# ScalarE's activation tables loaded by hand, ahead of the copies between two functions

## The chip, the cores and the metric

The kernel runs on one core of a Trainium2 chip. The metric is the device time of one execution in microseconds; the median of three runs before the change is 2151.17 us (2148.63 to 2153.15). The profile is of a single execution of its own.

## What is computed

Two layers of a hybrid decoder run on 256 prompt tokens and 8 sample tokens (264 columns). Each layer normalises its input, projects it, runs four mixers side by side, merges them by sigmoid gates, and adds a channel mixer with 128 x 128 experts, of which each token and head takes 16.

```
xn = rms_norm(x, ln1_g); p = xn @ w_in
y  = rwkv7(p) | hgrn2(p) | retention(p) | mlstm(p)      # four mixers
x  = x + (sum_m sigmoid(gate_m) * (y_m @ w_branch_m)) @ w_out
q  = rms_norm(x, ln2_g) @ peer_w_q                       # 8 heads, two halves
s1, i1 = top_k(q_a . keys_a, 16); s2, i2 = top_k(q_b . keys_b, 16)
top, j = top_k(s1[:, None] + s2[None, :], 16)            # 256 candidates
e = i1[j // 16] * 128 + i2[j % 16]                       # expert numbers
x = x + sum_e softmax(top)_e * gelu(xn . U[e]) * V[e]
```

ScalarE evaluates the functions in this: Exp, Ln, Sqrt, Sigmoid, Silu, Gelu, Tanh. It also copies results out of PSUM (`ACT.Copy`, `Identity`, `Square`, `Relu`, which the diff calls functions of any table).

## The kernel before

Channels lie on the 128 partitions, tokens on the free axis. TensorE multiplies 128 x 128 weight tiles into eight PSUM banks; SyncE's queue (SP) streams the weights into a ring of four slots; semaphores written out by hand order everything. Each engine has one program, and within an engine all is done in the order of the code: what stands behind a waiting instruction waits too.

Input projection (32 column tiles, L611): banks 0 and 1 in turn; ScalarE's `column_tile` (L1213) copies a tile out and frees its bank. Between the tiles ScalarE takes the HGRN functions: Sigmoids (L1223, L1224), Silu (L1225), Ln (L1231), Exp (L1234, L1235). VectorE's HGRN chain begins with L1655, which needs the Silu; it feeds head sums on TensorE (L620) that stand between the tiles.

RWKV low rank: Tanh and Sigmoid (L1270, L1271), small products (L699 to L706), four Sigmoids (L1277, L1278), two copies of the gate product (L1280) that free banks 6 and 7 for TensorE's gate tiles (L676), then Ln and Exp (L1286, L1287) of a norm, whose products are L706 and L712.

After the chunked RWKV scan come retention and mLSTM (`causal`), with small functions between. Then the samples: ScalarE copies two vectors (L1360, L1361), TensorE transposes all sample vectors (L904, L905), ScalarE copies them out (L1363, L1364), SP sends them through a scratch in HBM, and VectorE updates the sample states from there (from L1898). Gates, variances (Ln, Exp) and the output projection follow. `root` (L1178) takes the square roots of the norms.

Routing and experts: the scores of 8 heads lie in token rows; VectorE finds the top 16 in six pieces per group of two heads, handed out over the slot loop: `cand_positions` ends with the positions (L2070), `decode` (L2076) waits for ScalarE's copy of them (L1393, `positions_out`), `finish` (L2093) waits for the exponentials (L1398). The first group is done ahead of the loop: ScalarE copies its positions at query tile 5 and takes its exponentials at query tile 6 (L1421, L1423). The slot loop (s = 0 to 255: two token tiles of 128 tokens, and 128 slots, a head and a rank, for each) runs on four engines: POOL gathers one row of U and V for each of the 128 tokens (L1555, into four places in the ring and four in the arena), VectorE takes the dot product with xn (L2124), ScalarE the Gelu (L1445), the weight (L1446) and its diagonal (L1447), and TensorE adds the weighted rows (L1030), which frees the row. TensorE does products of densely used experts between (L1059 upwards, L1111 downwards). At s = 2, 17, 31, 45, 59, 73 and 87 ScalarE runs `numerators` (copy of positions, negation, two Exp) for the next group, at s = 178 for the samples.

In the kernel before no table load is written: each stands directly in front of the first activation that needs another table than the one loaded, behind the copies that the code has ahead of it.

Of the kernel before, what the change touches and what calls it, by code (L numbers as in the profile page):

```python
# [82 lines left out]


HG, RW, RT, ML = 0, 8, 16, 24

ACT_STEPS = ("hv", "hg", "ln", "eb", "ket", "vx", "proj", "lr", "r0", "kk", "e", "sv0", "vpad", "bv", "r2", "conv", "em", "dt", "sv", "svt", "og", "ysq", "it0", "it1")

# [82 lines left out]
def build(nc, A, O):  # L171

    with ExitStack() as ctx:
# [55 lines left out]
        def V(name, i=0, n=1):  # L229
            return par[:, PAR[name][0] + i:PAR[name][0] + i + n]  # L230
# [156 lines left out]
        def S(name):  # L387
            return once[name] if name in once else sems[name]
# [777 lines left out]
        @block.scalar  # L1166
        def _(e):
            own = Own(e, "act_own")
            act = e.activation

            def bank(b, n=N, lo=0, p0=0, p1=P):
                return ps[p0:p1, b, lo:lo + n]

            def eps(i):
                a = CONST_AT["eps"][0]
                return const[:, a + i:a + i + 1]

            def root(k, to):  # L1178
                e.wait_ge(S("pe_ss"), k)
                act(to, bank(7 if k % 2 else 2), ACT.Sqrt, bias=eps(0), scale=1.0 / D).then_inc(S("act_norm"), 1)  # L1180
# [18 lines left out]
            e.wait_ge(S("dve_lb"), 1)  # L1199
            own(act(lb_all[:, :], lb_all[:, :], ACT.Exp))  # L1200
            e.sem_inc(S("act_lb"), 1)
            for l in range(L):
                own.clear()
                if l:
# [2 lines left out]
                if l:  # L1207
                    for b in range(2):
                        e.sem_inc(bank_free[b], 1)
                root(2 * l + 1, rstd)  # L1210
                e.wait_ge(S("act_const"), 16)

                def column_tile(t, dst):  # L1213
# [8 lines left out]
                e.wait_ge(S("dve_xn"), 2 * KT * l + KT)  # L1222
                act(sgn[:, :, :], proj[:, HG + 2:HG + 4, :], ACT.Sigmoid, scale=-1.0).then_inc(S("act_step"), 1)  # L1223
                own(act(proj[:, HG + 2:HG + 4, :], proj[:, HG + 2:HG + 4, :], ACT.Sigmoid))  # L1224
                act(proj[:, HG:HG + 2, :], proj[:, HG:HG + 2, :], ACT.Silu).then_inc(S("act_step"), 1)  # L1225

                for t in range(8, 32):
                    column_tile(t, proj[:, t, :])
                    if t == 8:
                        e.wait_ge(S("dve_hg"), 1)  # L1230
                        act(lnf, proj[:, HG + 2:HG + 4, 0:SEQ], ACT.Ln).then_inc(S("act_step"), 1)  # L1231
                    if t == 10:
                        e.wait_ge(S("dve_hb"), 1)
                        act(eb, bcum, ACT.Exp)  # L1234
                        act(lnf, lnf, ACT.Exp).then_inc(S("act_step"), 1)  # L1235
                    if t == 14:
                        e.wait_ge(S("pe_step"), step("pe_ket"))
                        act(ket.rearrange("p a b -> p (a b)"), bank(7, 512), ACT.Copy).then_inc(S("act_step"), 1)
                    if t == 20:
                        e.wait_ge(S("pe_step"), step("pe_vt"))  # L1240
                        e.wait_ge(S("pool_hy"), SUB - 1)
                        for tt in range(TT):
                            src = bank(7, 256, 256 * tt).rearrange("p (h v) -> p h v", v=HD)
                            for c in range(NSUB // TT):
                                i = act(vexp[:, tt, :, c, :], src, ACT.Copy, scale=C("group")[:, c:c + 1])
                        i.then_inc(S("act_step"), 1)
                    if t == 26:
                        e.wait_ge(S("dve_hs"), NSUB)
                        e.dma_start(O["p_hg"][bass.ds(l, 1)].rearrange("a p (b c) -> p (a b) c", b=PR), hst[:, :, NSUB - 1, :]).then_inc(S("sp_fin"), 16)
# [26 lines left out]
                for pr in range(PR):  # L1276
                    act(loga[:, pr, :], bank(2 + pr), ACT.Sigmoid, bias=V("w0", pr))  # L1277
                    act(aa[:, pr, :], bank(4 + pr), ACT.Sigmoid, bias=V("a0", pr)).then_inc(S("act_wa"), 1)  # L1278
                for pr in range(PR):
                    act(gg[:, pr, :], bank(6 + pr), ACT.Copy).then_inc(S("act_wag"), 1)  # L1280
                e.wait_ge(S("act_wag"), 2)
# [2 lines left out]
                e.wait_ge(S("pe_step"), step("pe_kk"))  # L1284
                e.wait_ge(S("dve_kk2"), 2)
                own(act(t1[:, :, :], t1[:, :, :], ACT.Ln))  # L1286
                act(t1[:, :, :], t1[:, :, :], ACT.Exp, scale=-0.5).then_inc(S("act_step"), 1)  # L1287
                gate_tiles(RWKV_GATES // 2, (6, 7))
                e.wait_ge(S("dve_cum"), 1)
# [39 lines left out]
                    e.sem_inc(bank_free[b], 1)  # L1329
                e.wait_ge(S("dve_r1"), 1)  # L1330
                own(act(rows[0:4, 3, :], rows[0:4, 2, :], ACT.Exp, scale=-1.0))
                act(rows[0:4, 3, :], rows[0:4, 3, :], ACT.Ln, bias=const[0:4, CONST_AT["eps"][0] + 3:CONST_AT["eps"][0] + 4]).then_inc(S("act_step"), 1)
                gate_tiles(2, (6, 7))
                e.wait_ge(S("dve_cv"), 1)
                for t in range(4):
                    dst, src = (qr, kq)[t // 2][:, t % 2, :], cv[:, t, :]
                    act(dst[:, 0:SEQ], src[:, 0:SEQ], ACT.Silu, bias=V("cb", t))
                    act(dst[:, SEQ:N], src[:, SEQ:288].rearrange("p (b j) -> p b j", j=4)[:, :, 3], ACT.Silu, bias=V("cb", t)).then_inc(S("act_silu"), 1)

                act(out_conv[:, :, 0, :], cpad[:, :, SEQ:SEQ + 3], ACT.Copy)  # L1340
                for t in range(4):
                    i = act(out_conv[:, t, 1:NS + 1, :], cpad[:, t, SEQ + 3:].rearrange("p (b j) -> p b j", j=4)[:, :, 1:4], ACT.Copy)
# [11 lines left out]
                for b in (2, 3):  # L1354
                    e.sem_inc(bank_free[b], 1)
                gate_tiles(1, (7, 7))

                e.wait_ge(S("dve_sv"), 1)
                e.wait_ge(S("sp_dfin"), 48)
# [5 lines left out]

                act(proj[:, HG + 6:HG + 8, :], proj[:, HG + 6:HG + 8, :], ACT.Silu)
                act(proj[:, RT + 6:RT + 8, :], proj[:, RT + 6:RT + 8, :], ACT.Silu)
                act(proj[:, HG:HG + 6, :], proj[:, HG:HG + 6, :], ACT.Sigmoid)
                gate_tiles(1)
                act(side, side, ACT.Sigmoid)  # L1370
# [3 lines left out]
                e.wait_ge(S("dve_yc"), 1)  # L1374
                act(rs8[:, :, :], yy[:, :, :], ACT.Square).then_inc(S("act_step"), 1)
                gate_tiles(GATES_AT[3])
                for t in range(8):
                    e.wait_ge(S("pe_var"), t + 1)
                    act(fg8[:, t, :], bank(VAR_BANKS[t]), ACT.Ln, bias=eps(1 if t < 2 else 2)).then_inc(S("act_var"), 1)
                e.wait_ge(S("act_var"), 8)  # L1380
                act(fg8[:, :, :], fg8[:, :, :], ACT.Exp, scale=-0.5).then_inc(S("act_var"), 1)
                for b in BRANCH_BANKS:
                    e.sem_inc(bank_free[b], 1)
                gate_tiles(32 - EARLY_GATES - sum(GATES_AT))
                for kt in range(KT):
                    e.wait_ge(S("dve_x"), kt + 1)
                    with_gain(l, kt, V("ln2", kt))
                root(2 * l + 2, rstd)

                def positions_out(n, p1=P, nh=GH):  # L1390
                    e.wait_ge(S("dve_top"), n)
# [7 lines left out]
                    i.then_inc(S("act_top"), 1)  # L1399

                def numerators(n, p1=P, nh=GH):
                    positions_out(n, p1, nh)
                    exponentials(p1, nh)

                e.wait_ge(S("dve_qz"), 1)
                for o in range(KT + 1):
                    if PLAIN_TILES <= o < KT:
                        e.wait_ge(S("pe_wq"), o + 1)
                        act(qpe[:, o, :], bank(6 + o % 2, SEQ), ACT.Copy).then_inc(S("q_out"), 1)
                        own_cols = qz[:, o, :].rearrange("p (b h) -> p b h", h=PH)[:, :, o]  # L1410
                        act(own_cols, bank(6 + o % 2, NS, SEQ), ACT.Copy).then_inc(S("q_out"), 1)
                        if o % 2:
                            e.sem_inc(w_free[o // 2], 1)
                    if o and o % 2 == 0:
                        b = o // 2 - 1
                        e.wait_ge(S("pe_ps"), o)
                        for c in range(2):
                            i = act(sc0[:, 4 * b + c:4 * b + 4:2, :], bank(2 * (b % 2) + c, 256).rearrange("p (h k) -> p h k", k=P), ACT.Copy)
                        i.then_inc(S("act_ps"), 1)
                    if o == KT - 3:  # L1420
                        positions_out(1)  # L1421
                    if o == KT - 2:
                        exponentials()  # L1423
                def rows_out(tt):

                    e.wait_ge(S("pe_xt"), tt + 1)
                    for g in range(2):
                        i = act(xtok[:, tt, g * 512:g * 512 + 512], bank(6 - 2 * tt + g, 512), ACT.Copy)
                    i.then_inc(S("act_xt"), 1)
# [57 lines left out]
                for s in range(TT * P):  # L1487
# [24 lines left out]
                    gelu(s % SLOT, s + (SLOT if s >= samples else 0), gate_w[:, tt, n:n + 1])  # L1512
                    if s == samples + 2:
                        sums_out(2, 2)
                sums_out(1, 3)
                e.sem_inc(arrive, 1)
            root(2 * L + 1, rstd)
# [828 lines left out]
```

## Time and profile before

| | |
|---|---|
| timed runs, median of three | 2151.17 us |
| profiled execution | 2156.98 us |
| its span, first to last instruction | 2154.9 us |
| mean granted TensorE clock | 0.983 |
| VectorE busy | 1418.0 us, 66% |
| ScalarE busy | 861.5 us, 40% |
| GpSimd busy | 771.7 us, 36% |
| DMA | 568.77 MB, mean 264 GB/s |

An engine's busy share is an average over stages with different limits; the rows below are from single stages. In a timeline row the numbers are the start and the length in us, then engine, line and operation, output and input, the count of merged instructions, and in brackets the idle time before it and what ended it.

### The profile page before, as it was taken

Reading aid. Unit: us, or ns where it says so; the run is one execution under the profiler, and the core shown is the slowest. Engines: PE = TensorE matmul, PEld = TensorE weight load, DVE = VectorE, ACT = ScalarE, POOL = GpSimd, SP = SyncE. Lnnn points to the kernel's source line nnn. Section 1 sums busy time; section 2 is a strip of 40 time slices with the busy share of each in tenths; the row PEclk is TensorE's granted clock in tenths of the full one; section 3 lists DMA queues with packets and bytes.
Section 4 is the critical chain, followed back from the end, with each engine's and each line's share of the span. In section 5 each row is a group of like instructions: output and inputs, shape, how many; then the busy total and the mean of one; then the engine's idle time right before and its main releaser. Section 6 shows DMA issues by size and latency. Waiting matters only on the chain.

```text
span 2154.9 us, 38184 instructions
## 1 busy us (share of the span) xinstructions
PE 2012.0 (93%) x13140; PEld 1227.2 (57%) x13140; DVE 1418.0 (66%) x3429; ACT 861.5 (40%) x2484; POOL 771.7 (36%) x658
## 2 busy tenths in 40 slices
PE   7999999999999788999899998999999998889997
PEld 6877777864444223454478777888544432234444
DVE  3325565589998998545442354755998989965545
ACT  2211322155455775333332203222555468743332
POOL 0400000036555776455322000000555557755552
PEclk9999999999999999999999999999999999999998
DMA  7330333669999999999753212446899999999995
GB/s 286 117 118 2 122 129 112 252 238 329 334 353 384 360 354 358 368 377 391 320 191 119 98 37 89 150 140 229 307 322 372 358 382 357 362 383 392 369 381 216
DMA packets 121547, 568.77 MB, mean 264 GB/s; under 512 B 42504, under 2 KB 44712, under 8 KB 61864
## 3 DMA queue, kind: packets, MB, share of 16 engines
q0 software_dynamic: 76032, 389.07, 47.7%
q1 hardware_dynamic: 43648, 174.07, 22.2%
q10 hardware_dynamic: 1696, 3.45, 0.4%
q8 instruction: 95, 1.56, 0.3%
q14 instruction: 76, 0.62, 0.1%
HBM read 724.58 MB, written 6.58 MB: 339 GB/s over the span
## 4 chain that ended last, share of the span: by engine, by line
PE 58%; DVE 21%; issue 9%; DMA 6%; ACT 4%; POOL 1%; SPq 0%; another core or an unknown queue 0%; DVEq 0%; ACTq 0%; POOLq 0%
PE ps L1030 12%; PE ps L1111 11%; PE ps L611 10%; PE ps L676 6%; DVE arena L2124 5%; DMA arena<-in_uv,arena 4%; PE ps L1059 3%; PE ps L943 3%; PE ps L957 3%; PE ps L982 2%; DMA ring<-in_uv,arena 2%; DVE arena L2149 1%; DVE arena L2017 1%; DVE arena L2008 1%; DVE arena L2007 1%
## 5 line engine op out<-in xcount | busy, mean ns | idle before, releaser
L1555 POOL DMA_INDIRECT arena<-in_uv,arena x264 | 350.2, 1326 | 260.8 <-PE ps L1030 211.7
L1555 POOL DMA_INDIRECT ring<-in_uv,arena x264 | 329.3, 1247 | 244.8 <-PE ps L1030 191.6
L2124 DVE SCALAR_TENSOR_TENSOR arena<-arena 128x1024 bf16<-128x1024 f32 x264 | 319.8, 1224 | 120.5 <-DMA arena<-in_uv,arena 113.9
L2124 DVE SCALAR_TENSOR_TENSOR arena<-ring,arena 128x1024 bf16<-128x1024 f32 x264 | 320.2, 1224 | 117.0 <-DMA ring<-in_uv,arena 111.0
L1030 PE MATMUL ps<-arena 64*64 64x512 f32 x2112 | 293.5, 628 | 43.0 <-ACT arena L1447 42.6
L1030 PE MATMUL ps<-ring,arena 64*64 64x512 f32 x2112 | 288.8, 619 | 35.1 <-ACT arena L1447 32.7
L1445 ACT ACTIVATE arena<-arena 128x1 f32<-128x1 f32 x528 | 105.9, 201 | 508.2 <-DVE arena L2124 507.5
L1545 POOL COPY arena<-arena 128x8 uint32 (+1 forms) x66 | 42.0, 636 | 694.3 <-DVEq L2091 693.9
L1111 PEld LDWEIGHTS ps<-hold,ub 128*128 128x128 f32 x1024 | 180.0, 189 | 160.2 <-issue 142.8
L1111 PE MATMUL ps<-hold,ub 128*128 128x256 f32 x1024 | 268.1, 397 | 0.0
L676 PE MATMUL ps<-xn,ring 128*128 128x264 f32 x1024 | 244.6, 397 | 5.0 <-ACTq L1283 3.0
L676 PEld LDWEIGHTS ps<-xn,ring 128*128 128x128 f32 x1024 | 196.3, 194 | 41.1 <-issue 6.2
L1059 PEld LDWEIGHTS ps<-xn,ub 128*128 128x128 f32 x768 | 134.9, 191 | 133.9 <-issue 121.3
L1059 PE MATMUL ps<-xn,ub 128*128 128x256 f32 x768 | 207.2, 402 | 0.0
L611 PE MATMUL ps<-xn,ring 128*128 128x264 f32 x896 | 207.1, 390 | 0.0
L1447 ACT ACTIVATE arena<-const,arena 128x64 f32<-128x64 f32 x528 | 183.7, 348 | 17.2
L611 PEld LDWEIGHTS ps<-xn,ring 128*128 128x128 f32 x896 | 171.1, 192 | 33.8 <-issue 5.2
L1446 ACT ACTIVATE arena<-arena 128x1 f32<-128x1 f32 x528 | 155.6, 295 | 17.1
L1030 PEld LDWEIGHTS ps<-arena 64*64 64x64 f32 x2112 | 56.1, 133 | 132.8 <-issue 132.5
L1030 PEld LDWEIGHTS ps<-ring,arena 64*64 64x64 f32 x2112 | 56.1, 132 | 119.7 <-issue 119.6
L1216 ACT ACTIVATE arena<-ps 128x264 f32<-128x264 f32 x60 | 23.7, 395 | 208.4 <-PE ps L611 208.3
L1264 ACT ACTIVATE arena<-ps 128x264 f32<-128x264 f32 x50 | 19.5, 389 | 178.9 <-PE ps L676 178.6
(452 smaller groups left out, 2416.5 us busy)
## 6 DMA issues: line engine op xcount, KB each, us to landing
ring<-in_w SPq DMA_DIRECT2D x84, 1024.0 KB, 5.0
ub<-in_uv SPq DMA_DIRECT2D x64, 512.0 KB, 7.8
ub<-in_ud SPq DMA_DIRECT2D x48, 512.0 KB, 7.6
hold<-in_ud SPq DMA_DIRECT2D x16, 512.0 KB, 6.2
ring<-in_uv,arena POOLq DMA_INDIRECT x264, 9.2
arena<-in_uv,arena POOLq DMA_INDIRECT x264, 9.5
ub<-in_w SPq DMA_DIRECT2D x4, 1024.0 KB, 11.1
hold<-in_st SPq DMA_DIRECT2D x2, 2048.0 KB
```

The costliest lines, as they stand in the source:

```text
L611: m = mm(bank(b), w, xg[:, kt, :] if t < PLAIN_TILES else xn[:, kt, :], start=kt == 0, stop=kt == KT - 1)
L676: m = mm(bank(b), ring[:, j, at:at + P], xn[:, kt, :], start=kt == 0, stop=kt == KT - 1)
L943: m = mm(bank(b), ring[:, j, at:at + P], yy[:, 2 * m_ + k, :], start=k == 0, stop=k == 1)
L957: m = mm(bank(6 + o % 2), ring[:, j, at:at + P], src[:, kt, :], start=kt == 0, stop=kt == KT - 1)
L1030: m = mm(ps[chunk(q ^ half), SUM_BANK[tt] + half, :], dg[chunk(q), k, :], row(k)[chunk(q), D + 512 * half:D + 512 * half + 512], start=Fal ...
L1059: m = mm(bank(4 + j % 4, SEQ), u[:, kt * P:kt * P + P], xn[:, kt, 0:SEQ], start=kt == 0, stop=kt == KT - 1)
L1111: m = mm(bank(4 + dt // 2, SEQ, SEQ * (dt % 2)), ub[:, j % UB, dt * P:dt * P + P], hd[:, j, :], start=False, stop=False, skip_group_check= ...
L1445: own(act(hge[:, k:k + 1], hid[:, k:k + 1], ACT.Gelu))
L1446: own(act(hgg[:, k:k + 1], hge[:, k:k + 1], ACT.Copy, scale=gate))
L1447: act(dg[:, k, :], C("channel"), ACT.Copy, scale=hgg[:, k:k + 1]).then_inc(dg_full[k], 1)
L1555: e.indirect_dma_start(out=row(k), out_offset=None, in_=A["uv"], in_offset=bass.IndirectOffsetOnAxis(ap=ix[:, par, k:k + 1], axis=0), **sk ...
L2124: stt(prod[:, n % 2, :], u, 1.0, xtok[:, tt, :], ALU.mult, ALU.mult, accum_out=hid[:, k:k + 1]).then_inc(S("dve_hid"), 1)
```

## The change

`table(name)` writes a load of a named table and remembers it; `act` checks that the function belongs to the loaded table. The loads stand behind the last use of the table before, and so in front of the copies and waits up to the next function. In `numerators` the Exp load stands ahead of the copy of the positions and the Gelu load directly behind the exponentials. The first load stands at the head of ScalarE's program.

```diff
+ACT_TABLES = dict(exp_and_others=(ACT.Exp, ACT.Tanh, ACT.Abs), sigmoid_and_others=(ACT.Sigmoid, ACT.Tanh, ACT.Abs), sqrt_and_others=(ACT.Sqrt,),
+                  natural_log=(ACT.Ln,), gelu_and_others=(ACT.Gelu,), silu_and_others=(ACT.Silu,))
+ANY_TABLE = (ACT.Copy, ACT.Identity, ACT.Square, ACT.Relu)
...
-            act = e.activation
+            loaded = [None]
+            def table(name):
+                e.preload_act_table_set(name)
+                loaded[0] = name
+            def act(out, in_, func, **kw):
+                assert func in ANY_TABLE or func in ACT_TABLES[loaded[0]], (func, loaded[0])
+                return e.activation(out, in_, func, **kw)
+            table("exp_and_others")
...
             e.sem_inc(S("act_lb"), 1)
+            table("sqrt_and_others")
...
                 root(2 * l + 1, rstd)
+                table("sigmoid_and_others")
...
                 own(act(proj[:, HG + 2:HG + 4, :], proj[:, HG + 2:HG + 4, :], ACT.Sigmoid))
+                table("silu_and_others")
                 act(proj[:, HG:HG + 2, :], proj[:, HG:HG + 2, :], ACT.Silu).then_inc(S("act_step"), 1)
+                table("natural_log")
                 for t in range(8, 32):
                     column_tile(t, proj[:, t, :])
                     if t == 8:
                         e.wait_ge(S("dve_hg"), 1)
                         act(lnf, proj[:, HG + 2:HG + 4, 0:SEQ], ACT.Ln).then_inc(S("act_step"), 1)
+                        table("exp_and_others")
                     if t == 10:
                         e.wait_ge(S("dve_hb"), 1)
                         act(eb, bcum, ACT.Exp)
                         act(lnf, lnf, ACT.Exp).then_inc(S("act_step"), 1)
+                        table("sigmoid_and_others")
...
                     act(aa[:, pr, :], bank(4 + pr), ACT.Sigmoid, bias=V("a0", pr)).then_inc(S("act_wa"), 1)
+                table("natural_log")
                 for pr in range(PR):
                     act(gg[:, pr, :], bank(6 + pr), ACT.Copy).then_inc(S("act_wag"), 1)
...
                 own(act(t1[:, :, :], t1[:, :, :], ACT.Ln))
+                table("exp_and_others")
...
                 own(act(rows[0:4, 3, :], rows[0:4, 2, :], ACT.Exp, scale=-1.0))
+                table("natural_log")
                 act(rows[0:4, 3, :], rows[0:4, 3, :], ACT.Ln, bias=const[0:4, CONST_AT["eps"][0] + 3:CONST_AT["eps"][0] + 4]).then_inc(S("act_step"), 1)
+                table("silu_and_others")
                 gate_tiles(2, (6, 7))
...
+                table("exp_and_others")
                 act(out_conv[:, :, 0, :], cpad[:, :, SEQ:SEQ + 3], ACT.Copy)
...
                 gate_tiles(1, (7, 7))
+                table("silu_and_others")
                 e.wait_ge(S("dve_sv"), 1)
                 e.wait_ge(S("sp_dfin"), 48)
...
+                table("sigmoid_and_others")
                 act(proj[:, HG:HG + 6, :], proj[:, HG:HG + 6, :], ACT.Sigmoid)
...
                 gate_tiles(GATES_AT[3])
+                table("natural_log")
...
+                table("exp_and_others")
                 e.wait_ge(S("act_var"), 8)
...
+                table("sigmoid_and_others")
                 gate_tiles(32 - EARLY_GATES - sum(GATES_AT))
+                table("sqrt_and_others")
...
                 root(2 * l + 2, rstd)
+                table("exp_and_others")
...
                 def numerators(n, p1=P, nh=GH):
+                    table("exp_and_others")
                     positions_out(n, p1, nh)
                     exponentials(p1, nh)
+                    table("gelu_and_others")
...
                     if o == KT - 2:
                         exponentials()
+                        table("gelu_and_others")
...
+                table("sqrt_and_others")
                 sums_out(1, 3)
```

## Rows read from the trace of the kernel before

**Rows 1.** Page, part 1: engine, busy us, share of the span, instructions.
```profile
PE 2012.0 (93%) x13140; PEld 1227.2 (57%) x13140; DVE 1418.0 (66%) x3429; ACT 861.5 (40%) x2484; POOL 771.7 (36%) x658
```

**Rows 2.** ScalarE's groups: line, operation, count, busy us, mean ns, idle before.
```profile
L1398 ACT ACT_TABLE_LOAD x18 | 23.1, 1283 | 0.3
```

**Rows 3.** Timelines of ScalarE and TensorE, the start; then DMA issues.
```profile
9.82 1.28 ACT L1188 ACT_TABLE_LOAD   x1 [9.82 <-DVE xn L1590]
11.12 3.35 ACT L1188 ACTIVATE arena<-x,par 128x264 f32<-128x264 f32 x8
11.69 5.30 PE L611 MATMUL ps<-arena,ub 128*128 128x264 f32 x16 [11.69 <-ACT arena L1188]
...
ub<-in_w SPq DMA_DIRECT2D x2, 1024.0 KB, 9.1
```

**Rows 4.** Timelines of ScalarE, VectorE and TensorE, HGRN of layer 0.
```profile
46.03 1.28 ACT L1223 ACT_TABLE_LOAD   x1
50.49 0.42 DVE L1655 TENSOR_SCALAR arena<-arena,lb 128x264 f32<-128x264 f32 x1 [4.70 <-ACT arena L1225]
53.85 1.12 PE L620 MATMUL ps<-arena,const 128*128 128x512 f32 x2 [1.23 <-DVE arena L1663]
59.29 1.07 PE L620 MATMUL ps<-arena,const 128*128 128x480 f32 x2 [0.76 <-DVE arena L1679]
```

**Rows 5.** Timelines of ScalarE and TensorE, the gate product of layer 0.
```profile
161.14 0.49 ACT L1278 ACTIVATE arena<-ps,par 128x264 f32<-128x264 f32 x1
161.50 0.69 ACT L1280 ACTIVATE arena<-ps 128x264 f32<-128x264 f32 x2
162.39 7.38 PE L676 MATMUL ps<-xn,ring 128*128 128x264 f32 x32 [1.50 <-ACTq L1283]
169.95 1.13 PE L712 MATMUL ps<-arena,const 128*128 128x264 f32 x4 [0.18 <-DVEq L1732]
```

**Rows 6.** Timelines of TensorE and ScalarE, the sample vectors of both layers.
```profile
285.24 0.28 PE L904 MATMUL ps<-const,arena 128*96 128x128 f32 x1 [0.99 <-ACT arena L1361]
1346.58 0.22 ACT L1360 ACTIVATE arena<-arena 128x16 f32<-128x16 f32 x1 [0.27 <-DMA out_p_n<-arena]
```

**Rows 7.** Timelines of VectorE and ScalarE: the scores, and one routing event.
```profile
447.19 0.19 DVE L2093 TENSOR_REDUCE arena<-arena 128x2 f32<-128x32 f32 x1 [1.98 <-ACT arena L1398]
...
498.36 0.35 ACT L1447 ACTIVATE arena<-const,arena 128x64 f32<-128x64 f32 x1
498.61 1.04 ACT L1393 ACTIVATE arena<-arena 128x1024 bf16<-128x1024 uint32 x1
499.68 0.69 DVE L2076 TENSOR_TENSOR arena<-arena 128x1024 bf16<-128x1024 bf16 x1 [0.78 <-ACT arena L1393]
```

**Rows 8.** Waits, 458 to 700 us (total, times, longest); VectorE's timeline.
```profile
PE ps L1030 <- ACT arena L1447: 6.4, 7, 2.4
DVE arena L2076 <- ACT arena L1393: 5.4, 7, 0.8
DVE arena L2124 <- DMA arena<-in_uv,arena: 3.3, 4, 1.7
...
602.23 0.69 DVE L2076 TENSOR_TENSOR arena<-arena 128x1024 bf16<-128x1024 bf16 x1 [0.78 <-ACT arena L1393]
632.66 1.23 DVE L2124 SCALAR_TENSOR_TENSOR arena<-ring,arena 128x1024 bf16<-128x1024 f32 x1 [0.21 <-DVE arena L2070]
635.82 0.69 DVE L2076 TENSOR_TENSOR arena<-arena 128x1024 bf16<-128x1024 bf16 x1 [0.78 <-ACT arena L1393]
```

**Rows 9.** VectorE's row waits: slot 17 (timeline); slots 45, 59, 87 of layer 1 (waits).
```profile
503.23 1.23 DVE L2124 SCALAR_TENSOR_TENSOR arena<-ring,arena 128x1024 bf16<-128x1024 f32 x1 [0.86 <-DMA ring<-in_uv,arena]
...
DVE arena L2124 <- DMA arena<-in_uv,arena: 1.8, 2, 1.1
...
DVE arena L2124 <- DMA arena<-in_uv,arena: 1.4, 3, 0.9
...
DVE arena L2124 <- DMA ring<-in_uv,arena: 2.9, 3, 1.4
```

## The prediction

> **What bounds the kernel now.** I read the page first: TensorE is busy 93% of the span, ScalarE 40% [rows 1]. So ScalarE's own work costs nothing by itself; what counts is whom it keeps waiting. The second view is the list of ScalarE's groups: a table load takes 1283 ns wherever it stands, and 18 of the 72 loads are those ahead of the routing exponentials [rows 2]. The change adds no load and drops none: I count 2 plus 35 per layer in the diff, and the groups of before sum to the same 72. Every load only moves forward in ScalarE's queue, past copies and waits. So for each load I ask two things, in the timelines around it: does it now fall into idle time (then whoever waited for the activation behind it gains up to 1.28 us), and which copy stands behind it now (then whoever waits for that copy loses as much).
>
> The third view is the waits of the routing stage, 458 to 700 us. Seven times per layer VectorE waits 0.78 us for the copy of the positions (L1393) and TensorE waits for ScalarE, while VectorE waits only 3.3 us for rows that land in the arena [rows 8]. Between two such events VectorE is without any wait but one of 0.2 us: from 602.23 to 635.82 it works in order through 14 dot products and one group of routing, 33.59 us from event to event [rows 8]. So VectorE paces this stage.
>
> **Places where a load falls into idle time.**
> Start: the load at 9.82 stands behind the wait for x; the eight scaled copies start 0.02 us after its end, and TensorE's first product waits for the first of them until 11.69 [rows 3]. Loaded ahead, the copies start at about 9.85: -1.27 us, and TensorE works without a wait from there to 52.6, so it carries. Its bounds: the two weight blocks of tiles 0 to 3 land 9.1 us after their issue by the median [rows 3]; with the issue at 2.2 the first would be in by 11.3 at worst, and 0.4 of the gain would be left. Tile 0 needs only the first of the two, and they come one after the other, so I take the full gain.
> HGRN: the Sigmoid load at 46.03 moves in front of the tile copies, into idle time. VectorE's L1655 waits 4.70 us for the Silu behind it, and TensorE then waits 1.23 us and 0.76 us for VectorE [rows 4]. The chain ScalarE to VectorE to TensorE moves by 1.28; the second wait keeps TensorE tied to it. Layer 1 shows two such waits as well. 2 x -1.28 = -2.56. The Ln load now precedes tile 8's copy, but as everything ahead of it is 1.28 earlier, the copy ends when it did.
> Scores: the Exp load of the first routing group moves to behind the root, in idle time. VectorE waits 1.98 us for those exponentials at 447.19 [rows 7], so it gets 1.28 back; twice -1.28 = -2.56.
> No effect, since either the load stood in idle time already or nobody waits: Sigmoid ahead of L1271, Silu ahead of L1337 (TensorE runs gate tiles beside it), Exp ahead of L1347, both square-root loads ahead of the norms, the first Gelu load, and all loads with nothing between old and new place (Silu at L1225, Exp at L1287, Sigmoid at L1368, Ln and Exp of the variances).
>
> **Places where a load now holds up a copy.**
> RWKV low rank: the Ln load moves between the Sigmoids (the last ends at 161.63) and the two copies of the gate product (from 161.50, since activations back to back overlap by about 0.1). They free banks 6 and 7, for which TensorE waits 1.50 us until 162.39 already [rows 5]. The copies start at 162.95 instead, +1.45; TensorE gives back the 0.18 us that it waits for VectorE ahead of L712 [rows 5]: +1.27 per layer, 2.54. The Ln itself starts when it did, as ScalarE has no idle time there to put the load in.
> Sample vectors: the Silu load moves ahead of the two copies L1360 and L1361. In layer 0 ScalarE goes from the gate tile to them without a pause, and TensorE's transposes wait 0.99 us for them [rows 6]; the scratch transfer on SP's queue and VectorE's state update, on which the end hangs too, follow. +1.30. In layer 1 the copies wait 0.27 us for an output transfer first [rows 6], which the load covers: +1.03. Together 2.33.
>
> **Routing events.** Seven times per layer (slots 2, 17, 31, 45, 59, 73, 87) ScalarE ends the weight of one slot, copies the positions, negates, loads Exp, takes two exponentials, loads Gelu. It never idles there: at 498.61 the copy starts while L1447 ends at 498.71 [rows 7]. With the Exp load in front, the copy can start only at 498.71 + 0.02 + 1.28 = 500.01: +1.40. ScalarE's total is unchanged, so its next weights come when they did (0.1 later). But VectorE's L2076 stands in order behind the wait for the copy, at 499.68 after 0.78 us of waiting [rows 7], and all later dot products behind it. So each event costs the pacing engine +1.40 unless VectorE would have waited for rows of weights soon after. Bounds per event: 0 (such a wait of over 1.40 follows, or TensorE is the slower one) and 1.40. The rows decide event by event.
> Slot 2: no wait until the next event: +1.40 in both layers, 2.80 (this eats the gain at the scores).
> Layer 0, slot 17: a row is awaited for 0.86 us at 503.23 [rows 9], +0.54. Slots 31, 45, 59, 73: busy throughout, 4 x 1.40 = 5.60. Slot 87: all the 3.3 us of row waits [rows 8] fall behind it, 0.
> Layer 1, slots 17, 31 and 73: busy, 3 x 1.40 = 4.20. Slots 45 and 59: 1.8 and 1.4 us of row waits follow [rows 9], 0. Slot 87: 2.9 us [rows 9], 0.
> The eighth event per layer (samples, slot 178) lies where TensorE's down projection paces and VectorE waits for rows at most dots: 0; up to 1.40 if not.
>
> **Sum.** -1.27 - 2.56 - 2.56 + 2.54 + 2.33 + 2.80 + 0.54 + 5.60 + 4.20 = +11.62 us. It is made against the profiled execution, 2156.98 us (span 2154.9 and 2.1 around it), which is 5.8 above the median 2151.17 of the three timed runs; I lay it on the median: 2162.8 us.
>
> The trace shows a load as one row of 1.28 us with the next activation 0.02 us behind it [rows 3], and the terms above go by that. The Trainium skill (ScalarE: Activation LUTs, section What ACT_TABLE_LOAD costs) adds a drain of about 1.38 us to each switch, 2.66 us in all. By that every gain and every delay would about double, and the sum would be an estimated +26 us. The trace does not bear it out.
>
> **Rivals.**
> TensorE paces the routing. For it: the page's 93% [rows 1]. Against it: it waits for ScalarE seven times in this stretch [rows 8], as an engine does that is tied to these events. Then the events and the score gain are worth nothing: -1.27 - 2.56 + 2.54 + 2.33 = +1.04, 2152.2 us.
> Nothing is absorbed. Rows are fetched when TensorE frees their slots, so if VectorE's delay reaches TensorE in full, row waits move along and stay. All 14 events then cost 1.40: 19.60 in place of 13.14, +18.1, 2169.3 us. Against it: within one event's time TensorE is ahead of the delay, as its next weight comes on time.
> Faster: a load holds up only activations that need a table, and copies go on beside it. Then the copies at the gate product, the sample vectors and the positions are not delayed, and only the three gains stay: -1.27 - 2.56 - 2.56 = -6.4, 2144.8 us. It decides from the first load in front of a waiting copy, the Ln load at 161.6. For it: no row of before has a plain copy directly behind a load except the first eight, and those began only at its end [rows 3]; against it: exactly that row.
> The loads land where they were, put in front of the first use again: 2151.2 us.
>
> **How the numbers follow.** The forecast has 0.68, nothing absorbed 0.12, TensorE pacing 0.12, copies beside loads 0.05, loads unmoved 0.03. About 0.2% (4.3 us) is what a measurement of this kernel can tell from no change. The forecast and the full price are slower, 0.80; TensorE pacing and unmoved loads lie within 0.2%, 0.15; faster 0.05. The range 2152 to 2168 holds the forecast with half its events lost, TensorE pacing at its low edge, and the lower half of the full price; copies beside loads, unmoved loads and the rest of the full price, some 0.15 to 0.2, stay out.
>
> **What would show it.** In the profile after: 72 loads of 1283 ns; TensorE's first product near 10.4; VectorE's wait for the Silu 1.28 earlier; at the gate product TensorE's wait for ScalarE near 2.9 us instead of 1.50, ahead of the sample transposes near 2.3 instead of 0.99; VectorE's wait for L1393 near 2.2 us in place of 0.78 at each event, and the distance between events near 35.0 in place of 33.6 where no row wait falls. Row waits between events should shrink. The prediction is wrong if those distances stay at 33.6 (then TensorE paces, or the copies pass the loads), or if the down projection begins as early as before although the events are longer.

## The result, and the profile after

The changed kernel takes 2166.71 us (median of 6 runs, 2163.03 to 2175.13), the kernel before 2151.91 in the same session (6 runs, 2148.63 to 2153.41): a ratio of 1.0068 with a 95% interval of 1.0048 to 1.0088, so 10 to 19 us slower. The forecast was slower, 2162.8 us, 2152 to 2168. In one later session two of the 23 runs of before took 3890 and 4109 us; they are slow runs, and no ratio below counts them.

The two profiled executions lie only 6.66 us apart (2156.98 and 2163.64): that of before is slower than all its timed runs, that of after at the fast end of its own. The stages are therefore compared one by one below, with the profiles of all the kernels: a load is called late where it stands in the old place, early where it stands ahead of the copies or in idle time.

The page of the profile after, the engines (busy us, share, instructions) and the group of the table loads (busy us, mean ns, idle before), beside [rows 1, 2]:

```profile
PE 2006.9 (93%) x13140; PEld 1226.8 (57%) x13140; DVE 1416.8 (66%) x3429; ACT 863.3 (40%) x2484; POOL 753.5 (35%) x658
...
L1177 ACT ACT_TABLE_LOAD x72 | 92.4, 1283 | 2.1 <-PEq L2352 0.8
```

Still 72 loads of 1283 ns, and no engine is busy for even 2 us longer. The page hides the change; it shows in waits. In the kernels with hand-written loads every activation has the line of one helper (L1183, L1186 in a few) and every load L1177, so one goes by tile and time; TensorE's lines are 4 to 7 higher than before, VectorE's 35 to 42.

The timelines of the profile after: the start, HGRN, the gate product and the sample vectors of layer 0 (start us, us, engine, line, what; in brackets the idle time ahead and what ended it):

```profile
0.76 1.28 ACT L1177 ACT_TABLE_LOAD   x1 [0.76 <-PEq L2352]
9.96 3.35 ACT L1183 ACTIVATE arena<-x,par 128x264 f32<-128x264 f32 x8 [7.91 <-DVE xn L1628]
10.52 6.29 PE L615 MATMUL ps<-arena,ub 128*128 128x264 f32 x16 [10.52 <-ACT arena L1183]
...
53.23 3.72 PE L615 MATMUL ps<-xn,ring 128*128 128x264 f32 x16
57.72 1.07 PE L624 MATMUL ps<-arena,const 128*128 128x480 f32 x2 [0.77 <-DVE arena L1717]
...
156.80 1.28 ACT L1177 ACT_TABLE_LOAD   x1
158.09 0.67 ACT L1183 ACTIVATE arena<-ps 128x264 f32<-128x264 f32 x2
158.96 9.02 PE L680 MATMUL ps<-xn,ring 128*128 128x264 f32 x32 [2.92 <-ACTq L1306]
...
284.13 0.29 PE L908 MATMUL ps<-const,arena 128*96 128x128 f32 x1 [2.29 <-ACT arena L1183]
```

Against [rows 3 to 6]: the first load has left the path; TensorE's first wait in HGRN (1.23) is gone; the wait at the gate product has grown from 1.50 to 2.92, as the load now stands ahead of the two copies; the wait ahead of the sample transposes from 0.99 to 2.29. What the prediction did not have is the 9.02 us for the 32 matmuls that took 7.38 before.

One routing event, the starts of VectorE's L2114 at two later events, and the waits of 458 to 700 us (total, times, longest), beside [rows 7, 8]:

```profile
495.10 0.35 ACT L1183 ACTIVATE arena<-const,arena 128x64 f32<-128x64 f32 x1
495.46 1.28 ACT L1177 ACT_TABLE_LOAD   x1
496.76 1.69 ACT L1183 ACTIVATE arena<-arena 128x1024 bf16<-128x1024 uint32 x4
497.85 0.69 DVE L2114 TENSOR_TENSOR arena<-arena 128x1024 bf16<-128x1024 bf16 x1 [2.20 <-ACT arena L1183]
...
603.68 0.69 DVE L2114 TENSOR_TENSOR arena<-arena 128x1024 bf16<-128x1024 bf16 x1 [2.20 <-ACT arena L1183]
638.68 0.69 DVE L2114 TENSOR_TENSOR arena<-arena 128x1024 bf16<-128x1024 bf16 x1 [2.20 <-ACT arena L1183]
...
DVE arena L2114 <- ACT arena L1183: 15.4, 7, 2.2
PE ps L1034 <- ACT arena L1183: 13.6, 13, 2.1
```

VectorE waits 2.20 us for the positions instead of 0.78, the distance between these two events is 35.00 us instead of 33.59, and the 3.3 us of waits for rows by DMA are gone from the list of waits. TensorE's waits for ScalarE have doubled; which of the two engines paces, the first experiment decides.

### The profile page after: what moved, and what is told of

It is laid out like the page before. It is cut to its first block, busy times and chain, and to the rows that moved or that the text cites. A ratio compares the mean times of both kernels' runs of the same rounds, so it can differ in the third digit from the quotient of the medians.

```text
span 2161.5 us, 38184 instructions
## 1 busy us (share of the span) xinstructions
PE 2006.9 (93%) x13140; PEld 1226.8 (57%) x13140; DVE 1416.8 (66%) x3429; ACT 863.3 (40%) x2484; POOL 753.5 (35%) x658
## 4 chain that ended last, share of the span: by engine, by line
PE 57%; DVE 23%; issue 10%; ACT 5%; DMA 4%; POOL 1%; another core or an unknown queue 0%; DVEq 0%; SPq 0%; ACTq 0%; POOLq 0%
PE ps L1115 12%; PE ps L1034 10%; PE ps L615 10%; PE ps L680 8%; DVE arena L2162 6%; ACT arena L1183 3%; PE ps L947 3%; PE ps L961 3%; DMA ring<-in_uv,arena 3%; PE ps L986 2%; ACT L1177 1%; DMA arena<-in_uv,arena 1%; DVE arena L2187 1%; DVE arena L2055 1%; DVE arena L2046 1%
## 5 line engine op out<-in xcount | busy, mean ns | idle before, releaser
L1183 ACT ACTIVATE arena<-arena 128x1 f32<-128x1 f32 (+4 forms) x1180 | 325.7, 280 | 571.7 <-DVE arena L2162 537.6
L1593 POOL DMA_INDIRECT arena<-in_uv,arena x264 | 338.0, 1280 | 273.8 <-PE ps L1034 227.4
L1034 PE MATMUL ps<-ring,arena 64*64 64x512 f32 x2112 | 287.0, 616 | 44.0 <-ACT arena L1183 41.9
L1183 ACT ACTIVATE arena<-ps 128x264 f32<-128x264 f32 (+3 forms) x270 | 110.7, 438 | 486.7 <-PE ps L615 201.8
L1583 POOL COPY arena<-arena 128x8 uint32 (+1 forms) x66 | 33.5, 508 | 698.1 <-DVEq L2129 697.7
L1183 ACT ACTIVATE arena<-const,arena 128x64 f32<-128x64 f32 (+1 forms) x720 | 243.1, 359 | 17.2
L1177 ACT ACT_TABLE_LOAD x72 | 92.4, 1283 | 2.1 <-PEq L2352 0.8
L1098 PEld LDWEIGHTS ps<-arena 128*32 128x32 f32 x1024 | 20.1, 107 | 103.7 <-issue 103.7
```

What stands on the lines that cost most here:

```text
L1034: m = mm(ps[chunk(q ^ half), SUM_BANK[tt] + half, :], dg[chunk(q), k, :], row(k)[chunk(q), D + 512 * half:D + 512 * half + 512], start=Fal ...
L1177: e.preload_act_table_set(name)
L1183: return e.activation(out, in_, func, **kw)
L1593: e.indirect_dma_start(out=row(k), out_offset=None, in_=A["uv"], in_offset=bass.IndirectOffsetOnAxis(ap=ix[:, par, k:k + 1], axis=0), **sk ...
```

## The experiments

All are compared with runs of before in their own session; a kernel's ratio to before is the figure that carries from session to session, and its interval is some 2.5 to 5 us wide to either side. The runs came in four sessions; later expectations rest on the earlier ones.

**Events alone put back.** Edit in the function of the events (the first group keeps its early load):

```diff
 def numerators(n, p1=P, nh=GH):
-    table("exp_and_others")
     positions_out(n, p1, nh)
-    exponentials(p1, nh)
+    exponentials(p1, nh, True)    # copies, negates, then loads Exp
```

> The changed kernel, with the Exp load of the routing events alone put back behind the copy of the positions and the negation. My theory: VectorE paces the routing and each event with the load ahead of the copy costs it 1.40 us, 13.1 us by the sum of the prediction, 15.9 if slots 45 and 59 of layer 1 pay as well, which their row waits covered in the profile of before. So 2150.4 to 2153.6 us, the distance between events back at 33.6 and VectorE's wait for the copy at 0.78. Rival, TensorE paces the routing: the events cost nothing, and this kernel stays at 2166.7. Rival, the loss sits at the gate product and the sample vectors: it stays within 3 us of 2166.7.

Measured: 2153.45 us (12 runs), before 2154.46, ratio 1.0002 (0.9986 to 1.0018). VectorE's wait is back at 0.78, 5.4 us in seven waits; events lie 33.6 to 34.8 us apart in layer 0. So the events carry 0.66 of the 0.68%, or 14 us (some 8 to 20 with both intervals): both rivals fall.

**Gate product and sample vectors put back, events left early.**

```diff
     act(aa[:, pr, :], bank(4 + pr), ACT.Sigmoid, ...)
-table("natural_log")
 ... # gg copies, waits
+table("natural_log")
 own(act(t1[:, :, :], t1[:, :, :], ACT.Ln))
...
-table("silu_and_others")
 ... # waits, copies into sv, svt, svt2
+table("silu_and_others")
 act(proj[:, HG + 6:HG + 8, :], proj[:, HG + 6:HG + 8, :], ACT.Silu)
```

> The changed kernel, with the Ln load put back behind the copies of the gate product and the Silu load behind the copies of the sample vectors; the events as in the changed kernel. My theory: 4.9 us less than the changed kernel (2.54 and 2.33), 2161.8; TensorE's wait at the gate product back at 1.5 us and ahead of the sample transposes at 1.0. Rival, these two places carry the whole loss: 2152. Rival, TensorE's lead there is used up by a later wait: 2166.7, nothing gained.

Measured: 2159.97 us, ratio 1.0033 (1.0018 to 1.0048), 0.35% or 7.5 us below the changed kernel where 4.9 was expected. The direction is right; with both intervals (some 2 to 13 us) the run cannot tell 7.5 from 4.9, and the next ones take the two places apart.

**All three put back.** Both edits above; only the loads that fell into idle time are early.

> Both edits of the last two runs together: the loads at the start, at HGRN and at the scores stay early, those of the events, the gate product and the sample vectors stand behind the copies again. My theory: only the gains are left, -1.27 - 2.56 - 2.56 = -6.4 against before, 2145.5. Rival, a load written by hand costs something by itself wherever it stands: not below before, 2152 or more. Rival, the early gains are eaten by later waits: 2150 to 2152.

Measured: 2145.88 us (12 runs, 2139.26 to 2151.19), ratio 0.9957 (0.9940 to 0.9974): faster than both kernels, by 9.3 us (5.6 to 12.9) where -6.4 was expected. A hand-written load has no price of its own that eats the gains. Against the kernel with the events alone early, the events are worth 0.76%, or 16 us.

**The load doubled at each event.** One more `table("exp_and_others")` ahead of the copy.

> The changed kernel with a second Exp load (the same table again) behind the first at each of the eight events per layer, ahead of the copy of the positions. My theory, a load is 1.28 us of ScalarE in order and VectorE waits for all of it: the wait for the copy goes from 2.2 to 3.5 us, the distance between events from 35.0 to 36.3, and six events per layer pay, 12 x 1.28 = +15.4 against the changed kernel, 2182; up to +20.5 (2187) if the seventh and eighth event pay too. Rival, TensorE begins to pace or rows are late: less than half of that, below 2174. Rival, a load of a table that is already there is passed over: 2166.7, and no second row of 1.28 us.

Measured: ratio 1.0080 (1.0057 to 1.0104), and the trace has the group `x72 | 92.4, 1283` of the changed kernel: the second load of the same table did not reach the chip, as the last rival had it. It says nothing of the price; as a repeat of the changed kernel it gives that kernel's ratio again, within the intervals.

**The loads of the six places by hand, in the old places.** Only the loads that the prediction gives a cost or a gain go back (start, HGRN's Sigmoid, scores, gate product, sample vectors, events); the loads that it lists under "No effect", the Ln and Exp of HGRN and the Gelu behind the exponentials stay early, although the expectation speaks of every load.

```diff
-table(...)             # the early loads of the six places
+table(...)             # the same, directly ahead of the first use
```

> Every table load written by hand, but each where the automatic one stood: ahead of the first use of its table. My theory: the form of the load costs nothing, so no change against before beyond 2 us, and VectorE's row waits at slots 45 and 59 of layer 1 (distances 35.6 and 35.9 in the profile of before) come back. Rival, a load written by hand has a price of its own, such as a lost overlap of 0.1 us: 72 loads, +3 to +7 us.

Measured: 2155.41 us, ratio 1.0003 (0.9991 to 1.0014). So neither the form nor the loads left early cost anything that can be measured; the loss lies in the six places. In layer 1 the event at slot 59 comes 34.06 us behind that at slot 45, and that at slot 73 another 35.94 us later: of the two distances expected, 35.6 and 35.9, only the second came back.

**That, and the events' load early.** Diff: the first edit, reversed.

> As the last kernel, with one part of the change: the Exp load of the eight events per layer ahead of the copy of the positions. My theory: 13.1 us by the prediction's sum, 16 by the first two pairs of runs with and without it; so 13 to 16 over the kernel with all loads in their old places, and the six distances between the events of a layer 36.1, 35.0, 35.9, 35.0, 35.0, 35.0 again. Rival, the events only cost this because the scores' gain and the shorter stages ahead shift them against the row transfers: under 10 us.

Measured: 2168.23 us, ratio 1.0073 (1.0057 to 1.0090): 0.70% or 15 us for this part alone (some 11 to 19). The distances in layer 0 are 36.13, 35.01, 35.90, 34.94, 35.00, 34.96. The rival (under 10 us without the scores' gain) falls.

**The gate product's load early, alone.** The three gains, with the first half of the second edit reversed.

> The kernel with the three gains alone (2145.5 by its expectation, 2145.9 measured), with the Ln load put ahead of the copies of the gate product again. Theory one, TensorE's wait grows from 1.50 to 2.92 us and nothing else: +2.5 for both layers. Theory two, behind the longer wait TensorE's granted clock falls to the lower level and the 32 matmuls of the gate tiles take 9.0 us in place of 7.38, as in the profiles of the changed kernel: +2.5 and 2 x 1.64, together +5.8, and a mean granted clock about 0.002 lower than without it.

Measured: 2152.50 us, ratio 0.9997 (0.9986 to 1.0008): 0.40% or 8.6 us above the kernel with the three gains, the intervals together leaving some 4 to 13, which leaves out the 2.5 of theory one. The mean granted clock of the runs is 0.9840 against 0.9865. TensorE in windows of 2 us (stretch, length, busy us and matmuls, granted clock, DMA share, GB/s):

```profile
158.00:160.00 2.00, 0.55 (x3) 1.00 0.00 0
160.00:162.00 2.00, 2.00 (x6) 0.51 0.00 0
162.00:164.00 2.00, 2.00 (x7) 0.63 0.00 0
```

Behind the wait the granted clock goes to the lower of its two levels, 1.2 GHz, and six or seven matmuls are done in a stretch that holds eleven at the upper one. So theory two, at about 2.65 us per layer (from the first product of mLSTM's own gate weights, L697, to the transposes at L725: 27.8 to 27.9 us against 25.2 in the same stretch of before).

**Two different tables at each event.** The changed kernel with:

```diff
 def numerators(n, p1=P, nh=GH):
+    table("sqrt_and_others")
     table("exp_and_others")
     positions_out(n, p1, nh)
```

> The run with a doubled load had 72 loads in its trace as before: a second load of the same table did not reach the chip. Here the changed kernel loads another table (square root) and then Exp at each event, so that two loads stand ahead of the copy of the positions. My theory, VectorE paces and waits for all of it: its wait for the copy goes from 2.2 to 3.5 us, the distance between events from 35.0 to 36.3, and six to eight events per layer pay 1.28 each: +15.4 to +20.5 against the changed kernel. Rival, TensorE paces by now or rows are late: less than half of the 15.4.

Measured: 2185.17 us (4 runs), ratio 1.0145 (1.0126 to 1.0165), 0.77% or 16 to 17 us above the changed kernel. Its group of loads, ScalarE and VectorE at the event of slot 31, and the waits of 458 to 700 us:

```profile
L1177 ACT ACT_TABLE_LOAD x88 | 112.9, 1283 | 2.2 <-PEq L2353 0.8
...
535.83 2.57 ACT L1177 ACT_TABLE_LOAD   x2
538.41 1.69 ACT L1183 ACTIVATE arena<-arena 128x1024 bf16<-128x1024 uint32 x4
539.50 0.69 DVE L2115 TENSOR_TENSOR arena<-arena 128x1024 bf16<-128x1024 bf16 x1 [3.49 <-ACT arena L1183]
...
DVE arena L2115 <- ACT arena L1183: 24.4, 7, 3.5
```

16 loads more, and each event pays for its own: (24.4 - 15.4) / 7 = 1.29 us of waiting, and in layer 0 four distances of 36.24 to 36.29 where 34.95 to 35.00 stood; the other two grew by 1.36 and 1.53. VectorE paces with two loads as with one, and TensorE does not take over.

**TensorE's wait at the gate product filled.** The kernel with the gate product's load early, with products that nobody reads:

```diff
     m = mm(bank(pr), C("headsum"), t1[:, pr, :], start=True, stop=True)
 m.then_inc(S("pe_step"), 1)
+e.wait_ge(S("act_wa"), 2)
+for i in range(6):
+    mm(bank(3), C("headsum"), xn[:, i, :], start=True, stop=True)
 gate_tiles(RWKV_GATES // 2, (6, 7))
```

> The kernel with the Ln load early at the gate product alone (2152.5 measured), with six useless products of TensorE (128x264, into a bank that nobody reads any more) inside its wait there, as soon as the four Sigmoids are done; the wait for the copies stays, only less of it is idle. Theory, the clock falls because TensorE stands idle for 2.9 us: with its longest idle stretch under 1.6 us the granted clock stays at the upper level, the 32 matmuls behind it take 7.4 us again in place of 9.07, and 2 x 1.7 of the time comes back, 2149. Rival, the fall comes with the table load or with something else at this place: still 9.07 us, 2152.5 or more.

The trace, TensorE at the gate product of layer 0 in the kernel without the filling and with it:

```profile
159.45 9.07 PE L680 MATMUL ps<-xn,ring 128*128 128x264 f32 x32 [2.92 <-ACTq L1306]
```

```profile
156.46 2.94 PE L714 MATMUL ps<-xn,const 128*128 128x264 f32 x12 [0.80 <-ACT arena L1186]
159.23 7.28 PE L680 MATMUL ps<-xn,ring 128*128 128x264 f32 x32
...
158.00:160.00 2.00, 2.00 (x11) 1.00 0.00 0
160.00:162.00 2.00, 2.00 (x11) 1.00 0.00 0
162.00:164.00 2.00, 2.00 (x11) 1.00 0.00 0
```

With TensorE busy through most of the same load the clock stays up and the 32 matmuls take 7.28 us, in both layers. So it is the idle time that costs the clock, and not the load. The time itself moved less than expected: 2152.25 us, ratio 0.9992 (0.9981 to 1.0004), not told from the 0.9997 without, nor from the 2149 expected. The filling took 2.94 us instead of half of that (each product is two matmuls in the trace), ended 0.65 us after the copies would have let TensorE go on, and left a gain of 1.14 us per layer of the 1.8.

**The sample vectors' load early, alone.** The three gains, with the second half of the second edit reversed.

> The kernel with the three gains alone (2145.9 measured), with the Silu load ahead of the copies of the sample vectors again. By the prediction: 2.33 more, 2148.2, TensorE's wait ahead of the transposes 2.29 in place of 1.0 to 1.5, and all later stages as much later. Theory from the traces so far: the wait of 2.1 us for VectorE behind it, at the state transposes, takes the delay up, and the fall of the granted clock that follows the longer of the two waits moves from there to here: from the gate tiles ahead to the start of the output projection 176 to 178 us in either case, no change, 2146.

Measured: 2145.85 us (7 runs), ratio 0.9968 (0.9951 to 0.9984). That is not told from 0.9957, but the 0.11% between them are 2.4 us, so the runs alone do not tell the 2.33 of the prediction from nothing either. The traces say more. TensorE ahead of the sample transposes and of the state transposes (L918) of layer 0, in the kernel with the three gains, and with the load early:

```profile
281.09 0.29 PE L908 MATMUL ps<-const,arena 128*96 128x128 f32 x1 [1.48 <-ACT arena L1183]
323.15 1.33 PE L918 MATMUL ps<-const,arena 128*128 128x32 f32 x8 [2.06 <-DVE arena L1962]
```

```profile
279.42 0.28 PE L908 MATMUL ps<-const,arena 128*96 128x128 f32 x1 [2.29 <-ACT arena L1183]
...
321.17 1.08 PE L918 MATMUL ps<-const,arena 128*128 128x32 f32 x8
```

The wait of 2.06 us for VectorE at L918 is gone, and with it the lower clock behind it: 0.50 at 324 to 328 us without the edit, 0.52 to 0.63 at 280 to 284 with it. The delay itself is not taken up: the state transposes start 41.9 to 42.1 us behind the sample transposes in layer 0 of seven profiles with the load late, and 41.75 to 42.1 with it early. What is given back is the clock: from the state transposes to the output projection it is 31.07 us where the clock falls once behind them (32.74 in the first of the two shown, where it stays down twice as long) and 29.28 to 29.39 where it does not. In two profiles with the load early (the doubled load and the two tables) the clock of layer 0 did not fall at the sample transposes, and there the wait and the slow stretch behind it are still in place. That with the doubled load, the transposes and windows behind each:

```profile
285.46 0.28 PE L908 MATMUL ps<-const,arena 128*96 128x128 f32 x1 [2.29 <-ACT arena L1183]
327.29 1.08 PE L918 MATMUL ps<-const,arena 128*128 128x32 f32 x8 [1.83 <-DVE arena L1962]
...
286.00:288.00 2.00, 2.00 (x11) 1.00 0.19 53
330.00:332.00 2.00, 2.00 (x6) 0.50 0.00 0
```

Its layer 0 takes 180.3 us from L725 to the output projection, that of the two tables 180.6, where the early load with the fall moved takes 177.2 to 178.9.

**One table set for logarithm and exponential.** The three gains, with the edit:

```diff
-natural_log=(ACT.Ln,)
+natural_log_exp_and_others=(ACT.Ln, ACT.Exp)
...
 own(act(t1[:, :, :], t1[:, :, :], ACT.Ln))
-table("exp_and_others")
 act(t1[:, :, :], t1[:, :, :], ACT.Exp, scale=-0.5)
```

and the same at HGRN, the rows and the variances.

> The kernel with the three gains alone (2145.9 measured), with one table set that has both the logarithm and the exponential in place of two: after each Ln its Exp needs no load, and neither does the Ln behind the Exp of the mLSTM rows, four loads per layer less, 64 in the trace. Theory: a load counts only where someone waits for ScalarE just behind it. At the gate product VectorE waits 4.7 us for the Exp, which comes 1.28 earlier, but TensorE, which paces there, waits only 0.18 us for VectorE: 2 x 0.18. At HGRN, the rows and the variances the load stands in ScalarE's idle time. So 0 to 1 us less, 2145 to 2146, no change that can be measured. Rival, loads cost wherever they stand: 8 x 1.28 = 10 us less, 2135.6. Rival, the activations of the other set are slower: above 2148.

Measured: 64 loads, VectorE's wait for the Exp at the gate product down from 4.73 to 3.44 us, the stretch from L697 to L725 0.42 us shorter per layer; 2146.20 us (8 runs), ratio 0.9957 (0.9941 to 0.9974), that of the kernel with the three gains. Eight loads less, and nothing to measure: each stood where nobody on the path waited for it, but for those 0.42 us.

## Why the prediction was right, and where its steps were not

The sign and the size hold, and the largest term is the one that the prediction named. Step by step:

- **Start, -1.27: right on average.** From the arrival that lets VectorE begin (6.31 before, 6.43 after) to the eight copies it is 4.81 and 3.53 us: -1.28. But TensorE's first 16 matmuls took 5.30 to 6.84 us in the three profiles with the load late and 5.24 to 6.83 in the ten with it early. From that arrival to the first sum of squares (L584 before, L588 after) it is 11.18 us late and 9.90 early by the mean, with 10.5 to 12.1 and 9.2 to 10.8 in single profiles: -1.28, under a spread that is larger.
- **HGRN, -2.56: right where it was worked out.** From the sum of squares to the second wait's end it is 42.47 to 42.49 us in the three profiles with the load late, 41.06 to 41.08 in the ten with it early; in layer 1 40.94 and 39.53. So -1.42 twice. Further on the clock blurs it: up to the gate weights (L693, L697 after) a fall of the clock stands in layer 0 in all three late profiles and in one of the ten early ones, in layer 1 in one of three and in eight of ten.
- **Scores, -2.56.** VectorE's wait fell from 1.98 to 0.70, 2 x -1.28. Right.
- **Gate product, +2.54: mis-sized.** The wait grew by 1.42, as worked out from [rows 5]. Left out was what the wait does to the clock: 1.64 us more for the 32 matmuls behind it. Net of the 0.18 and a little later, +2.65 per layer, 5.3 in all, twice the term.
- **Sample vectors, +2.33: failed.** The longer wait is there (0.99 to 2.29), and the state transposes do follow about as much later, as the step said. What it put at nothing is again the clock: with the load late it falls behind the state transposes in most profiles, with the load early mostly ahead of them, where the time goes into a wait for VectorE that is there anyway. From L721 before to the output projection (L943 before, 4 lines more after) seven profiles with the load late take 179.5 us in layer 0 and 178.2 in layer 1 by the mean, five with it early 179.1 and 178.0: -0.6 in all, with up to 3 us between single profiles, so nothing that can be told from 0. How much of this another kernel would see is not known: it hangs on where the clock happens to fall.
- **Routing events, +13.14: the sum right, two items wrong.** From the copy at slot 2 to that at slot 87 the eight profiles with the load late take 204.0 us in layer 0 and 206.9 in layer 1 by the mean, the four with one early load 211.9 and 212.0: +7.9 and +5.1, 13.0 for the two layers. Slots 31, 45, 59 and 73 of layer 0 cost 1.39 to 1.41 each against the profile of before. Slot 17 of layer 0 was to cost 0.54, since a row was awaited for 0.86 us [rows 9]; in the seven other late profiles that wait is not there and the event costs 1.36. Slots 45 and 59 of layer 1 were to cost nothing, and together they do: the early load makes the distance behind slot 45 34.94 us where the late profiles have 33.9 to 34.5 (35.60 in that of before), and that behind slot 59 35.05 where they have 35.85 to 36.3. Slot 87 and the eighth event cost nothing, as forecast: from the copy at slot 87 to the next layer's sum of squares it is 415.0 to 415.8 us early and 416.0 to 419.7 late, and the copy that it starts from comes 1.40 later early.

Summed: about -1.3 - 2.8 - 2.6 + 5.3 - 0.6 + 13.0 = +11.0 us, against 11.62 in the prediction. That they agree is luck: the gate product missed by +2.8 and the sample vectors by -2.9, and both for the same reason, the clock that the prediction left out. Between 11.0 and the 14.8 of the medians lies less than the interval; the mean granted clock, 0.9833 in the runs of after against 0.9846 in those of before of the four sessions, points the same way.

Why the two profiles show 6.66 only: the mean granted clock is 0.983 in that of before and 0.986 in that of after. Worked out from these two figures and the spans, TensorE ran at the lower level for 73 us and 61 us; at half the work in that time, an estimated 6 us of difference are the clock's. A stretch of nearly 7 us of it stands at 126 us before, with no counterpart after. A profile of one execution carries such luck with it.

Of the rivals: that TensorE paces falls with the events put back alone and early alone, worth 14 and 15 us. That copies go on beside a load falls with the wait of 2.92. That nothing is absorbed falls with the row waits that are gone between 458 and 700 us, and with 13.0 us for the events in place of 19.60. That loads stay where they were falls with the first row of the timelines.

On the drain of about 1.38 us that the Trainium skill (ScalarE: Activation LUTs, section What ACT_TABLE_LOAD costs) adds to a switch of tables: at the event shown above the load begins at 495.46, 0.01 us after the activation ahead of it ends, the copy 0.02 us after the load, and the copy's reader waits 1.42 us longer than before. With a second table loaded there the wait grew by another 1.29. Here the price is the row of 1.28 us and the lost overlap, and nothing beside them.

## What to carry to other kernels

A table load blocks its engine's queue: the copies of the gate product, behind the load at 156.80 that takes 1.28, begin at 158.09. Move a load into idle time of its engine, ahead of a wait; never ahead of a copy that another engine is already waiting for, since such a copy ran here under whatever table was loaded. The version that keeps the first kind and puts back the second beat both kernels by 0.4% and 1.1%. The number of loads matters little: eight fewer changed nothing that could be measured, 16 moved past one copy each cost 14 to 16 us in the runs and 13 in the traces.

When a wait on the matrix engine grows, look also at the granted clock behind it and at the next wait of the same engine. At the gate product the clock doubled the price; at the sample vectors a fall that moved ahead of the next wait gave the price back.

## What the hardware showed that was not expected

The clock's part: with waits of 2.92 us at the gate product the granted clock behind them was at the lower level in every profile and both layers (after, and the four others with that load early whose waits were left as they are, ten stretches); with waits of 1.50 us in none of those with it late. At the sample vectors, with 2.29 us, it was lower in most, though in two profiles of layer 0 not. The length of the wait alone does not decide: at the state transposes of layer 1 of before (L914) the clock fell to 0.57 behind a wait of 1.07 us. What else does was not tried. A second load of the table that is already loaded, written directly behind the first, left no row in the trace.
